# The first two products behind each of two norms, taken from x times the norm's column, with the norm's factor and the shift applied to their result

### What is the reference?

```python
def rmsnorm(x, g):
    xf = x.astype(jnp.float32)
    y = xf * lax.rsqrt(jnp.mean(xf * xf, axis=-1, keepdims=True) + EPS)
    return (y * g.astype(jnp.float32)).astype(x.dtype)

def modulate(h, shift, scale):
    return h * (1.0 + scale[:, None, :]) + shift[:, None, :]

def swiglu(h, w1, w3, w2):
    return (jax.nn.silu(h @ w1) * (h @ w3)) @ w2
...
    h = modulate(rmsnorm(x, norm_ffn1_g[l]), sh1, sc1)
    x = x + 0.5 * g1[:, None, :] * swiglu(h, ffn1_w1[l], ffn1_w3[l], ffn1_w2[l])

    h = modulate(rmsnorm(x, norm_mix_g[l]), sh2, sc2)
    z = h @ w_in[l]
    ...                       # short convolution and attention on z
    x = x + g2[:, None, :] * y

    h = modulate(rmsnorm(x, norm_ffn2_g[l]), sh3, sc3)
    x = x + 0.5 * g3[:, None, :] * swiglu(h, ffn2_w1[l], ffn2_w3[l], ffn2_w2[l])
return rmsnorm(x, final_norm_g)
```

### What was edited?

With x' = x times the column (1 + scale) * gain, h is x' * r + shift, where r is the norm's factor of each token. The first two units behind each norm are multiplied with x' itself, which ScalarE and VectorE split as each tile of x is updated (`plain_part`, `plain_rest`). Their results are multiplied with r from `norm_bank`, and the product of shift and weights (`share`, `share_columns`, `share_copy`), one number for each output column, is added. The steps of these two units stand among the column sums and the spread. The dummy products at both boundaries are gone. The later units use h as before; at the first boundary h overwrites x' tile by tile once both units have used it (`plain_used`), at the second x' lies in a place of its own (`late_h`, `late_l`). The KV norm's column sum and spread move one unit later. On VectorE and ScalarE the splits of the third to fifth units stand among and behind the tiles of h.

```diff
@@ -472,14 +477,34 @@
                     act.wait_ge(g_ready, FREE + f * FT + i + 1)
                     act.activation(gh[:, bass.ds(i, 1), :], gbuf[:, :].unsqueeze(1), ACT.Copy).then_inc(gh_ready, 1)
+            def plain_part(dst, d, which):
+                act.activation(dst[:, bass.ds(d, 1), :], xres[:, bass.ds(d, 1), :], ACT.Copy,
+                               scale=a_cols[:, which, bass.ds(d, 1)]).then_inc(plain_hi, 1)
             def down(base, n, upd, final=False):
-                with act.Fori(0, DT // 2) as m:
+                act.wait_ge(cols_ready, 4)
+                with act.Fori(0, DT // 2 - 1) as m:
                     for s in range(6):
                         p, kk = divmod(s, 3)
                         if kk == 2:
                             act.wait_ge(x_upd, upd + 2 * m + p + 1)
                             square(n, 2 * m + p, (SQ_BASE[n] + p) % 2, xres[:, bass.ds(2 * m + p, 1), :])
                         split_hi(base + 6 * m + s + 2, s % 2, 48 * m + landed(base + s + 2))
+                        if kk == 2:
+                            plain_part(hh, 2 * m + p, 1)
+                for s in range(6):
+                    d = DT - 2 + s // 3
+                    last = base + 3 * (DT - 2) + s + 2
+                    if s == 2:
+                        act.wait_ge(x_upd, upd + d + 1)
+                        square(n, d, (SQ_BASE[n] + d) % 2, xres[:, d, :])
+                    split_hi(last, s % 2, landed(last))
+                    if s == 5:
+                        act.wait_ge(x_upd, upd + d + 1)
+                        square(n, d, (SQ_BASE[n] + d) % 2, xres[:, d, :])
+                    if s % 3 == 2:
+                        plain_part(hh, d, 1)
             def token_squares(t):
...
@@ -555,11 +580,27 @@
             root(N_MIX, D_MODEL)
-            norm_model(N_MIX, 3)
+            for k in range(DT):
+                if k < DT - 1:
+                    act.wait_ge(plain_used, k + 1)
+                else:
+                    act.wait_ge(unit_done, U_Z + 2)
+                norm_hi(AP_BASE[N_MIX] + k, hh[:, k, :], mods[:, 3 * DT + k:3 * DT + k + 1])
+                if k == 3:
+                    split_hi(U_Z + 2, 0, landed(U_Z + 2))
+                if k == 5:
+                    split_hi(U_Z + 3, 1, landed(U_Z + 3))
+            split_hi(U_Z + 4, 0, landed(U_Z + 4))
+            for j in range(KT):
+                act.wait_ge(unit_done, U_Z + j + 1)
+                act.activation(zkv[:, j, :], pb[j][:, :], ACT.Copy).then_inc(zkv_raw, 1)
+            act.wait_ge(share_copied, 1)
             for j in range(KT + QT + 1):
                 n = U_Z + j + 2
-                if j + 2 == KT + QT:
+                if j < 3:
+                    pass
...
@@ -740,19 +782,37 @@
             for o in range(3, len(O_UNITS)):
                 upper, pair = O_UNITS[o]
                 last = o == len(O_UNITS) - 1
-                if not last:
-                    unit_hi(U_O + o + 2)
+                unit_hi(U_O + o + 2)
                 if upper:
                     for d in (2 * pair, 2 * pair + 1):
                         act.wait_ge(x_upd, DT + d + 1)
                         square(N_FFN2, d, (SQ_BASE[N_FFN2] + d) % 2, xres[:, d, :])
-                if last:
-                    unit_hi(U_O + o + 2)
+                    for d in (2 * pair, 2 * pair + 1):
+                        plain_part(late_h, d, 2)
             root(N_FFN2, D_MODEL)
-            norm_model(N_FFN2, 6)
-            up(U_A2, 1)
+            for k in range(DT):
+                norm_hi(AP_BASE[N_FFN2] + k, hh[:, k, :], mods[:, 6 * DT + k:6 * DT + k + 1])
+                if k == 3:
+                    split_hi(U_A2 + 2, 0, landed(U_A2 + 2))
+                if k == 5:
+                    split_hi(U_A2 + 3, 1, landed(U_A2 + 3))
+            for b in range(2):
+                act.wait_ge(unit_done, U_A2 + b + 1)
+                act.activation(turned[:, b * SEQ:(b + 1) * SEQ], pb[2 + b][:, :], ACT.Copy).then_inc(first_raw, 1)
+            act.activation(vcol[:, V_COLS + 9:V_COLS + 10], kst[:, K_COLS:K_COLS + 1], ACT.Sigmoid)
+            act.wait_ge(unit_done, U_A2 + 3)
+            act.activation(sigb[:, :], pb[0][:, :], ACT.Sigmoid).then_inc(sig_ready, 1)
+            split_hi(U_A2 + 4, 0, landed(U_A2 + 4))
+            act.wait_ge(share_copied, 2)
+            act.wait_ge(first_normed, 1)
+            act.wait_ge(s_ready, FREE + FT + 2)
+            act.activation(sigb[:, :], turned[:, 0:SEQ], ACT.Sigmoid, bias=bias_col[:, 4:5]).then_inc(sig_ready, 1)
+            split_hi(U_A2 + 5, 1, landed(U_A2 + 5))
+            act.wait_ge(g_ready, FREE + FT + 1)
+            act.activation(gh[:, 1, :], gbuf[:, :], ACT.Copy).then_inc(gh_ready, 1)
+            act.wait_ge(g_ready, FREE + FT + 2)
...
@@ -835,6 +895,38 @@
                 for _ in range(n):
                     pe.matmul(pb[bank][:, 0:3 * P], exact[:, 0, :], exact[:, :, :], start=True, stop=True)
+            def plain_step(base, b, k, ph, pl, bank, lo_base):
+                if k == 0:
+                    unit(base + b)
+                pe.wait_ge(plain_lo, lo_base + k + 1)
+                last = three(bank[:, :], [(cols(wh[b], k), cols(wl[b], k), ph[:, k, :], pl[:, k, :])], k == 0, k == DT - 1)
+                if k == DT - 1:
+                    last.then_inc(unit_done, 1)
+                elif b == 1:
+                    last.then_inc(plain_used, 1)
+            def share_columns(turn_):
+                pe.wait_ge(share_step, 16 * (turn_ + 1))
+                for b in range(2):
+                    last = pe.matmul(pb[6][:, b:b + 1], acc[:, b * P:(b + 1) * P], one_col, start=True, stop=True)
+                last.then_inc(share_done, 1)
+            def old_sums(n, applied):
+                pe.wait_ge(u_ready, applied)
+                pe.wait_ge(sq_added, ADD_BASE[n] + DT - 1)
+                for t in range(TT):
+                    pe.matmul(norm_bank[:, t:t + 1], cols(sacc, t), one_col, start=t == 0, stop=False, skip_group_check=True)
+            def last_sums(n, slot):
+                pe.wait_ge(sq_ready, SQ_BASE[n] + DT)
+                for t in range(TT):
+                    last = pe.matmul(norm_bank[:, t:t + 1], cols(sq[:, slot, :], t), one_col, start=False, stop=True, skip_group_check=True)
+                last.then_inc(col_done, 1)
             def first_pair(base, hbase):
...
@@ -1000,21 +1092,30 @@
             mod_columns(N_MOD - 1)
             down(U_B1, 0, N_MIX, 2, DT // 2)
             pe.wait_ge(exact_ready, 1)
-            warm(WARM_SQUARES)
-            norm_sum_last(N_MIX, (SQ_BASE[N_MIX] + DT - 1) % 2, AP_BASE[N_MIX])
-            warm(WARM_ROOT)
+            old_sums(N_MIX, AP_BASE[N_MIX])
+            def z_step(b, k):
+                plain_step(U_Z, b, k, hh, hl, pb[b], 0)
+            z_step(0, 0)
+            z_step(0, 1)
+            last_sums(N_MIX, (SQ_BASE[N_MIX] + DT - 1) % 2)
+            z_step(0, 2)
+            z_step(0, 3)
+            share_columns(0)
             norm_spread(N_MIX)
-            warm(WARM_NORMED)
-            first_pair(U_Z, AP_BASE[N_MIX])
+            for k in range(HALF):
+                z_step(1, k)
+                z_step(0, HALF + k)
+            for k in range(HALF, DT):
+                z_step(1, k)
             for j in range(2, KT + QT + 1):
...
@@ -1235,16 +1336,29 @@
             out_steps(4, (3,)).then_inc(unit_done, 1)
             for o in range(5, len(O_UNITS)):
                 out_unit(o)
-            warm(WARM_SQUARES)
-            norm_sum_last(N_FFN2, (SQ_BASE[N_FFN2] + DT - 1) % 2, AP_BASE[N_FFN2])
-            warm(WARM_ROOT)
+            def a_step(b, k):
+                plain_step(U_A2, b, k, late_h, late_l, pb[2 + b], DT)
+            pe.wait_ge(x_upd, DT + 4)
+            for k in range(HALF):
+                a_step(0, k)
+            old_sums(N_FFN2, AP_BASE[N_FFN2])
+            last_sums(N_FFN2, (SQ_BASE[N_FFN2] + DT - 1) % 2)
+            a_step(1, 0)
+            a_step(0, HALF)
+            share_columns(1)
             norm_spread(N_FFN2)
-            warm(WARM_NORMED)
+            for k in range(1, HALF):
+                a_step(1, k)
+                a_step(0, HALF + k)
+            for k in range(HALF, DT):
+                a_step(1, k)
             pe.wait_ge(x_upd, 2 * DT)
-            first_pair(U_A2, AP_BASE[N_FFN2])
-            with pe.Fori(1, FT) as i:
+            for b in range(2):
+                unit(U_A2 + 2 + b)
+                h_product(pb[b][:, :], b, AP_BASE[N_FFN2]).then_inc(unit_done, 1)
+            with pe.Fori(2, FT) as i:
                 up_tile(U_A2, 1, i, N_FFN2)
             down(U_B2, 1, N_FINAL, 0, DT // 2)
...
@@ -1386,7 +1502,30 @@
                 dve.scalar_tensor_tensor(out=xd, in0=pb[bank][:, :].unsqueeze(1), scalar=gate, in1=xd,
                                          op0=ALU.mult, op1=ALU.add).then_inc(x_upd, 1)
-            def down_pair(base, f, n, upd, m, splits=6, sums=2, behind=None):
```

(117 more changed lines are left out.)

### What does the profiler show before the change?

How to read it: one execution, slowest core, us unless ns; L and a number is a source line. 1 busy time by engine, 2 the same in 40 slices (tenths; PEclk the granted TensorE clock), 3 DMA queues, 4 the chain that set the end, 5 groups by cost and what they waited for, 6 DMA issues and landing times.

```text
span 1016.4 us, 13232 instructions
## 1 busy us (share of the span) xinstructions
PE 994.8 (98%) x4574; PEld 816.5 (80%) x4574; DVE 526.8 (52%) x718; ACT 367.6 (36%) x544; POOL 51.9 (5%) x79
## 2 busy tenths in 40 slices
PE   7999999999999999999999999999999999999997
PEld 3678888888888888788888887788888888888886
DVE  3867876787664333644475535643343343433332
ACT  5243323233232222431256533544444444423321
POOL 2011111111000000000000320000000000000000
PEclk9999999999999999999999999999999999999998
DMA  9767866687452333133221112223323323333332
GB/s 328 239 183 231 268 208 213 201 250 233 129 174 87 106 96 101 53 83 98 68 72 39 42 58 88 63 83 103 99 86 103 101 85 103 96 96 95 90 99 83
DMA packets 178987, 127.87 MB, mean 126 GB/s; under 512 B 5408, under 2 KB 165986, under 8 KB 178960
## 3 DMA queue, kind: packets, MB, share of 16 engines
q1 hardware_dynamic: 170560, 97.93, 32.1%
q0 software_dynamic: 8400, 29.58, 8.7%
HBM read 125.39 MB, written 2.10 MB: 125 GB/s over the span
## 4 chain that ended last, share of the span: by engine, by line
PE 92%; DVE 3%; DMA 2%; ACT 1%; issue 1%; SPq 0%; DVEq 0%; ACTq 0%
PE pb L793 86%; DMA ada_start<-in_ada_w_dram 1%; PE pb L929 1%; DMA raw<-in_ffn_w_dram 1%; PE pb L830 1%; DVE hl L1307 1%; DVE ubuf L1314 1%; PE pb L837 1%; DVE wl L1275 0%; PE pb L812 0%; PE pb L903 0%; ACT wh L424 0%; PE pb L920 0%; DVE ptl L1745 0%; PE pb L1077 0%
## 5 line engine op out<-in xcount | busy, mean ns | idle before, releaser
L793 PE MATMUL pb<-hh,wh 128*128 128x512 f32 x896 | 352.4, 393 | 5.2 <-DVE hl L1307 2.0
L793 PE MATMUL pb<-hh,wl 128*128 128x512 f32 x896 | 349.0, 389 | 0.0
L793 PE MATMUL pb<-hl,wh 128*128 128x512 f32 x896 | 348.7, 389 | 0.0
L1275 DVE TENSOR_TENSOR wl<-raw,wh 128x1024 fp32r<-128x1024 f32 x156 | 191.1, 1225 | 272.9 <-ACT wh L424 272.7
L424 ACT ACTIVATE wh<-raw 128x1024 fp32r<-128x1024 f32 x159 | 168.4, 1059 | 429.9 <-PE pb L793 421.6
L793 PEld LDWEIGHTS pb<-hh,wh 128*128 128x128 f32 x896 | 168.2, 188 | 45.2 <-DVE hl L1307 4.6
L793 PEld LDWEIGHTS pb<-hh,wl 128*128 128x128 f32 x896 | 168.2, 188 | 35.3
L793 PEld LDWEIGHTS pb<-hl,wh 128*128 128x128 f32 x896 | 168.3, 188 | 33.5
L793 PE MATMUL pb<-gh,wh 128*128 128x512 f32 x352 | 137.0, 389 | 0.0
L793 PE MATMUL pb<-gh,wl 128*128 128x512 f32 x352 | 137.0, 389 | 0.0
L793 PE MATMUL pb<-gl,wh 128*128 128x512 f32 x352 | 136.9, 389 | 0.0
(11 more groups left out here) (233 smaller groups left out, 719.0 us busy)
## 6 DMA issues: line engine op xcount, KB each, us to landing
raw<-in_ffn_w_dram SPq DMA_DIRECT2D x102, 512.0 KB, 3.7
ada_ring<-in_ada_w_dram POOLq DMA_DIRECT2D x56, 512.0 KB, 5.3
raw<-in_ffn_w_dram SPq DMA_DIRECT2D x32, 448.0 KB, 3.4
raw<-in_w_in_dram SPq DMA_DIRECT2D x17, 512.0 KB, 3.8
ada_start<-in_ada_w_dram SPq DMA_DIRECT2D x16, 512.0 KB, 9.4
raw<-in_w_out_dram SPq DMA_DIRECT2D x8, 512.0 KB, 3.4
x_nat<-in_x_dram SPq DMA_DIRECT2D x4, 512.0 KB, 5.3
out_dram<-o_nat SPq DMA_DIRECT2D x8, 256.0 KB, 2.9
```

Of the source, the lines that this page charges most:

```text
L793: last = pe.matmul(o, a, b, start=start and j == 0 and t == 0, stop=stop and j == len(pairs) - 1 and t == 2)
L1275: dve.tensor_tensor(wl[par][:, :], raw[par][:, :], wh[par][:, :].bitcast(F32), ALU.subtract).then_inc(lo_ready, 1)
```

### How long did it take before?

| | before |
|---|---|
| time, median of 3 runs | 1018.29 us (1018.04 to 1019.28) |
| the profiled execution's own time, and its span | 1018.19 us, 1016.4 us |
| TensorE busy | 994.8 us, 98% of the span |
| VectorE busy | 526.8 us, 52% |
| ScalarE busy | 367.6 us, 36% |
| chain that ended last: TensorE's share | 92% |
| dummy products of `warm` (line 837) | 67, of 337 ns each |
| granted clock of TensorE over the span | 0.997 |

### Did it help?

The kernel needs nearly the same time, 0.42% less.

| | before | after |
|---|---|---|
| time, median of 7 runs each | 1018.26 us (1017.86 to 1019.34) | 1014.37 us (1012.13 to 1015.51) |
| ratio, with its 95% interval | | 0.9958 (0.9947 to 0.9968) |
| the profiled execution, and its span | 1018.19 us, 1016.4 us | 1013.98 us, 1012.2 us |
| VectorE busy | 526.8 us | 550.3 us |
| granted clock over the span | 0.997 | 0.994 |

What follows compares the result with a forecast made beforehand. The prediction took TensorE to bound the kernel, at 98% of the span. It summed 6.2 - 1.8 at the first boundary and 6.8 - 1.7 at the second to 9.5 us gained, giving 1008.8 us, range 1005.0 to 1013.0.

Steps and rivals of the forecast that it cites:

- The step that failed: During the down and out products, the added copy, subtract and sixteen small share steps fall into idle ScalarE and VectorE time.
- The gross gain of the first boundary: First boundary: 9.9 us of lost TensorE time recovered, less 3.7 us for sums, spread and shift's share, giving 6.2 us.
- the deduction: First boundary: 1.8 us given back, 1 us of stalls on tiles of h and 0.8 us where KV sums wait.
- The gain of the second boundary: Second boundary: 6.8 us gross, less 1.7 us of waiting for the third unit's split.
- the 1.7 us taken off for the third unit's late split: Second boundary: spread comes 1.6 us later, third unit's split lands about 1.6 us after TensorE asks; 1.7 us lost.
- the gross 6.8: Second boundary: 10.5 us recovered, less 3.7 us for sums, spread and shift's share, before waits are taken off.
- The strongest way to a slower kernel: Chained 128-column share steps and longer KV norm order delay TensorE over 6 us per boundary, near 1022 us; slower 0.03.

### Why was the prediction wrong?

**The main cause.** At the second boundary the change puts sixteen small VectorE steps (the shift times the weights of two units, 128 x 128 elements each) into the end of the out projection, on an engine that was nearly full. They take 2 x 2.91 = 5.8 us, 0.28 to 0.35 us each. In the kernel before, VectorE was busy without a gap from 615.6 to 627.5 us and then free for 1.85 + 3.00 = 4.85 us up to the last updates of x at 633.59. The change added to this not only the 5.8 us but also the low parts of x' for six tiles, 4.0 us, so no idle time was left: the first eight made the first unit's weight split 1.0 us late, the second eight held up the last updates of x from about 630.9 to 634.47 us, so the column sums waited 2.0 us, and TensorE's clock fell behind the wait. With only these sixteen steps cut to two, the stretch from the attention's value product to the second FFN's down part, with the out projection and the second boundary in it, took 364.97 us instead of 369.91 (370.12 before the change), and the kernel 1007.7 us instead of 1014.4 (on another chip, on which the kernel before was 0.7 us slower). The 4.94 us are, by starts, 1.04 in front of the first step that needs no norm, 2.19 in front of the sums and 1.58 between the sums and the first product behind the spread, where the clock was low; 0.13 is left. The first two, 3.2 us, are VectorE's lateness. How much of the clock's part belongs to it is less sure: with eleven dummy products in the gap in front of the sums these began as late and the profiled execution gained nothing, but the median was 1011.8 us, and three of its four executions have no trace. A second trace of the changed kernel lost 1.3 us more, all of it while the clock was low.

**The step that failed.** The prediction said that the extra work, these steps among it, "falls into idle time of ScalarE and VectorE". For both engines in the first FFN that held: from its first product with split weights to its last TensorE took 358.08 us before and 358.00 after. In the out projection no wait of TensorE ended with ScalarE either. For VectorE in the out projection it was wrong. Windows of 4 us of the kernel before (columns: busy us and instructions of TensorE, its weight loads, VectorE, ScalarE and GpSimd, then clock, DMA share, GB/s) have VectorE busy for 3.82, 3.87 and 3.38 us up to 628 us, with free time only from 627.5 on:

```profile
616.00:620.00 4.00, 3.07 (x13) 2.55 (x14) 3.82 (x6) 2.22 (x3) 0.00 (x0) 1.00 0.40 135
620.00:624.00 4.00, 4.00 (x19) 3.33 (x18) 3.87 (x6) 2.33 (x3) 0.00 (x0) 1.00 0.09 21
624.00:628.00 4.00, 4.00 (x20) 3.30 (x19) 3.38 (x5) 1.27 (x2) 0.00 (x0) 1.00 0.53 150
628.00:632.00 4.00, 4.00 (x19) 3.33 (x18) 1.22 (x1) 1.06 (x1) 0.00 (x0) 1.00 0.32 97
632.00:636.00 4.00, 3.61 (x20) 3.06 (x18) 2.10 (x3) 1.60 (x3) 0.00 (x0) 1.00 0.42 126
```

Those of the changed kernel show it full to the end:

```profile
616.00:620.00 4.00, 3.07 (x14) 2.25 (x13) 4.00 (x6) 3.24 (x6) 0.00 (x0) 1.00 0.01 2
620.00:624.00 4.00, 4.00 (x19) 3.27 (x18) 3.87 (x7) 2.24 (x4) 0.00 (x0) 1.00 0.47 135
624.00:628.00 4.00, 4.00 (x20) 3.30 (x18) 3.83 (x7) 2.60 (x4) 0.00 (x0) 1.00 0.44 129
628.00:632.00 4.00, 3.13 (x14) 2.35 (x13) 3.75 (x10) 1.02 (x1) 0.00 (x0) 1.00 0.01 2
632.00:636.00 4.00, 2.73 (x12) 1.89 (x11) 3.75 (x10) 0.76 (x3) 0.00 (x0) 1.00 0.44 131
```

The profile page's 52% for VectorE is an average over the kernel and hides this.

**The low parts of x'.** These too were counted as free. The first pair stands in the packed stretch ahead of two updates and made the weight split of the out projection's seventh unit late: attention and out projection took 120.70 us instead of 119.36. With these low parts made later, on top of the cut shares, they took 119.45 us; with the shares cut alone, 120.64.

**The gross gain of the first boundary** was forecast as 6.2 us and 1.8 us were taken off for waits, 4.4 net. Measured: 5.27 us. The mechanism is as forecast (dummy products replaced by steps that need no norm, the KV sums waiting 0.66 us, the third and fourth units nearly in time); the deduction was too large, about 0.9 us, as the waits came to 0.16 and 0.66 us. VectorE had room there: sixteen steps of the same kind, between 393.68 and 401.4 us, delayed the last update of x by only about 0.4 us (0.64 us behind the column sums' first start, where it was 0.20 us behind the first dummy product). No run took these steps out, but from the last product of the first FFN to the third unit TensorE has no wait at this boundary. The same code was next to free there and cost 4.9 us at the other.

**The gain of the second boundary** was forecast as 6.8 - 1.7 = 5.1 us; it gave 0.21, and 5.15 (370.12 - 364.97) once the shares were cut. That this meets the 5.1 is luck, as two misses cancel there. From the out projection's last product on, 6.43 us were gained: the 1.7 us taken off for the third unit's late split were too much, as TensorE waited 0.72 and 0.17 us in front of the third and fourth unit. And 1.28 us, which the prediction had at nothing, were lost in front of that. With the low parts made later too, the whole gain was 6.35 us, near the gross 6.8.

**The start.** 1.25 us went in front of the first boundary, 1.33 of them in the first 42 us: eight matmuls of the conditioning product ran from 20.58 to 25.80 us instead of 20.95 to 24.47, and the granted clock was 0.69 from 20.5 to 26 us, where it was 1.00 before the change. No term of the prediction had it. It came back in a second trace of the changed kernel; how it hangs together with the change is open. It was also absent where the shares were cut: there the first FFN's last product started 2.0 us earlier than in the changed kernel, which is why that kernel gained 7 us on it and not 5.

**The strongest way to a slower kernel**, share steps and the KV order holding TensorE up by over 6 us at each boundary, named the right steps with the wrong size and place: 4.9 us at the second, next to nothing at the first.

The sum of the three gains measured: 5.27 + 0.21 - 1.25 = 4.2 us in the profiled executions, 3.9 in the medians, against 9.5.

### What carries over to other kernels?

Before counting added work on another engine as free, look at that engine's busy time in windows of a few us around the place where it goes, not at its share of the span: 5.8 us of steps cost next to nothing at one boundary and 4.9 us at the other. Sums over tiles might be made in a few wide instructions, or earlier, where there is room; neither was tried here, but the many small ones pay for each instruction (0.35 us for 128 columns, 0.74 us for 512). A moved instruction on a full engine moves the wait: with one share put behind the updates the sums came 2.2 us earlier and the next split 1.35 us late.

### What did the runs show of the hardware?

A step of 128 columns on VectorE took 0.352 us and one of 512 columns of the same kind 0.74 us (the plain low parts, 1.41 for two that overlap in part), so a quarter of the elements costs nearly half the time. The Trainium skill, "VectorE: DVE Perf Modes", in the section "The TRN2 errata", says that operations on SBUF pay a fixed latency for each instruction, so that many small tiles pay it each time; this trace agrees in kind.

When TensorE's granted clock fell (0.53 from 640 to 642 us in the changed kernel), wide matmuls started 0.43 us apart instead of 0.23 (639.16, 639.59, 640.01 us), the level of 1.2 GHz. The Trainium skill, "TensorE: Matmul & The Clock Gate", section "Wait — 56ns, not 53.3ns?", gives 426.7 ns for 512 columns at that level, and the trace agrees; for the upper level it gives 215.7 ns, and here it was 227 ns, so for this kernel the measurement decides.

The clock fell in places where it had not been expected: behind a gap of 2.0 us; also, in one execution, with that gap filled by eleven dummy products (clock 0.52 from 640 to 643 us; a wait of 0.84 us in front of the first step that needs no norm was still there); and at the second boundary with the old code and all its dummy products in one execution (0.56 from 634 to 637 us), where the kernel before, with the same instructions there, kept 1.00. A fall of the clock in one trace is therefore no proof that the gap ahead of it caused it. What speaks for a link in the changed kernel's case is that the clock fell at the second boundary in all four traces with the whole shares there, and in neither of the two with the shares cut.
